# A two-layer decoder step on one core: order of the first loads, a router computed by tokens, and other counts of clock products

**Profiler page.** How to read it: one execution, slowest core, us unless ns; L and a number is a source line. 1 busy time by engine, 2 the same in 40 slices (tenths; PEclk the granted TensorE clock), 3 DMA queues, 4 the chain that set the end, 5 groups by cost and what they waited for, 6 DMA issues and landing times.

```text
span 1388.8 us, 23808 instructions
## 1 busy us (share of the span) xinstructions
PE 1368.5 (99%) x8300; PEld 1260.8 (91%) x8300; DVE 1074.6 (77%) x1593; ACT 824.8 (59%) x1223; POOL 165.8 (12%) x177
## 2 busy tenths in 40 slices
PE   8999999999999999999999999999999999999997
PEld 8998999899999999999988998986888888888886
DVE  5868977966766664456689879756999999999987
ACT  5455558624433333343555586355888888888885
POOL 3100002502000000000000025011121021021010
PEclk9999999999999999999999999999999999999999
DMA  6543244344544444444432454597999999999991
GB/s 236 161 128 96 92 149 140 127 141 147 171 148 139 146 142 142 146 136 144 150 106 92 137 155 133 157 350 264 394 396 394 405 381 375 406 379 372 404 351 57
DMA packets 83401, 298.31 MB, mean 215 GB/s; under 512 B 9584, under 2 KB 10864, under 8 KB 83312
## 3 DMA queue, kind: packets, MB, share of 16 engines
q1 hardware_dynamic: 77472, 277.73, 56.8%
q0 software_dynamic: 5408, 18.72, 4.6%
q10 hardware_dynamic: 432, 0.66, 0.1%
HBM read 285.50 MB, written 11.58 MB: 214 GB/s over the span
## 4 chain that ended last, share of the span: by engine, by line
PE 93%; DVE 5%; ACT 1%; DMA 0%; issue 0%; ACTq 0%; DVEq 0%
PE ps L1441 19%; PE ps L1443 19%; PE ps L1442 19%; PE ps L1736 10%; PE ps L1740 9%; PE ps L1737 9%; DVE wlo L914 1%; PE ps L1542 1%; DVE hs L1146 1%; PE ps L1772 1%; PE ps L1518 1%; PE ps L1558 1%; DVE ig L1133 1%; PE ps L1699 1%; PE ps L1727 0%; DMA raw<-w_mix 0%
## 5 line engine op out<-in xcount | busy, mean ns | idle before, releaser
L914 DVE TENSOR_TENSOR wlo<-raw,whi 128x1024 fp32r<-128x1024 f32 x231 | 288.0, 1248 | 135.1 <-ACT whi L552 128.1
L989 DVE TENSOR_TENSOR mwlo<-mraw,mwhi 128x1024 fp32r<-128x1024 f32 x290 | 343.8, 1221 | 29.9 <-ACT mwhi L552 25.2
L552 ACT ACTIVATE mwhi<-mraw 128x1024 fp32r<-128x1024 f32 x290 | 304.3, 1061 | 61.1 <-PE ps L1740 57.9
L552 ACT ACTIVATE whi<-raw 128x1024 fp32r<-128x1024 f32 (+1 forms) x217 | 227.2, 1048 | 163.2 <-DMA raw<-w_mix 95.9
L1441 PE MATMUL ps<-xuh,whi 128*128 128x336 f32 x576 | 184.3, 320 | 2.6 <-DVE wlo L1003 2.0
L1442 PE MATMUL ps<-xul,whi 128*128 128x336 f32 x576 | 182.6, 317 | 0.0
L1443 PE MATMUL ps<-xuh,wlo 128*128 128x336 f32 x576 | 182.5, 317 | 0.0
L1441 PE MATMUL ps<-xnh,whi 128*128 128x336 f32 (+1 forms) x544 | 174.6, 321 | 0.0
L1443 PE MATMUL ps<-xnh,wlo 128*128 128x336 f32 (+1 forms) x544 | 170.9, 314 | 0.0
L1442 PE MATMUL ps<-xnl,whi 128*128 128x336 f32 (+1 forms) x544 | 170.7, 314 | 0.0
L1736 PE MATMUL ps<-mwhi,xeh 128*128 128x512 f32 x384 | 152.8, 398 | 0.3 <-ACT xeh L552 0.3
(11 more groups left out here) (324 smaller groups left out, 2671.1 us busy)
## 6 DMA issues: line engine op xcount, KB each, us to landing
mraw<-w_moe SPq DMA_DIRECT2D x292, 512.0 KB, 8.2
raw<-w_mix SPq DMA_DIRECT2D x159, 512.0 KB, 3.5
raw<-w_ffn SPq DMA_DIRECT2D x72, 512.0 KB, 3.5
x<-x_in SPq DMA_DIRECT2D x4, 336.0 KB, 5.2
tok_d<-xt POOLq DMA_DIRECT2D x6, 224.0 KB, 4.3
ysum_d<-zero POOLq DMA_DIRECT2D x3, 448.0 KB, 11.0
ysum<-ysum_d POOLq DMA_DIRECT2D x3, 448.0 KB, 10.7
o_y<-nt SPq DMA_DIRECT2D x8, 168.0 KB, 1.9
```

Of the source, the lines that this page charges most:

```text
L552: return nc.scalar.activation(out, in_, ACT.Copy)
L914: v.tensor_tensor(wlo[c % RING][:, :, :], raw[c % RING][:, :].rearrange("p (k n) -> p k n", n=P), f32(whi[c % RING][:, :, :]), ALU.subtrac ...
L989: v.tensor_tensor(mwlo[q % MRING][:, :, :], mraw[q % MRING][:, :].rearrange("p (k n) -> p k n", n=512), f32(mwhi[q % MSPLIT][:, :, :]), AL ...
```

**Old kernel.**

| what | us |
| --- | --- |
| median of 3 runs | 1386.56 (1386.21 to 1388.04) |
| profiled execution, its own time | 1391.63 |
| its span in the profile | 1388.8 |
| TensorE busy in the span | 1368.5 |
| VectorE busy | 1074.6 |
| ScalarE busy | 824.8 |

**Task.**

```python
for l in range(2):
    z = rmsnorm(x, ln_mix[l]) @ w_in[l]            # q, k, v, recurrent x, gate, two merge gates
    att = windowed_attention(q, k, v)               # with sinks
    rec = rglru(conv4(xr)) * gelu(yr)
    x = x + (sigmoid(ga) * (att @ w_att_proj) + sigmoid(gr) * (rec @ w_rec_proj)) @ w_out
    h = rmsnorm(x, ln_ffn[l])
    if l == 0:
        x = x + swiglu(h, w_gate, w_up, w_down)
    else:                                           # top 2 of 8 experts
        logits = h @ w_router + b_router
        x = x + sum(combine[:, e] * swiglu(h, *w_exp[e]) for e in range(8))
y = rmsnorm(x, ln_final)
```

**Patch.** The first loads all go through one queue (except the parameters), in the order raw half 0, feature row 0, raw half 1, feature row 1, the other rows, chunk 1. The first Sqrt of ScalarE stands ahead of the first copies. Chunks 0 and 1 are both split by halves. The router's products take the features as the stationary operand, token third by token third, so that logits come out by tokens and neither copy nor transposes follow. The counts of clock products change from (11, 7, 3, 20) to (11, 10, 4, 16). In the expert loop ScalarE splits two chunks instead of three ahead of the first gathered rows. The last norm works on four quarters instead of two halves.

```diff
-N_WARM = (11, 7, 3, 20)
+N_WARM = (11, 10, 4, 16)
...
         def _(sy):
-            for q in range(4):
+            sy.dma_start(raw[0][:, 0:512], w_mix[0, 0, :, 0:512]).then_inc(raw_half, 16)
+            sy.dma_start(x[:, 0:1, :], x_in[:, 0:1, :]).then_inc(x_first, 16)
+            sy.dma_start(raw[0][:, 512:CH], w_mix[0, 0, :, 512:CH]).then_inc(raw_loaded[0], 16)
+            sy.dma_start(x[:, 1:2, :], x_in[:, 1:2, :]).then_inc(x_loaded[0], 16)
+            for q in range(1, 4):
                 sy.dma_start(x[:, 2 * q:2 * q + 2, :], x_in[:, 2 * q:2 * q + 2, :]).then_inc(x_loaded[q], 16)
             sy.dma_start(raw[1][:, :], w_mix[0, 1]).then_inc(raw_loaded[1], 16)
...
             act.dma_start(par[:, :, :], par_in).then_inc(par_loaded, 16)
-            act.dma_start(raw[0][:, 0:512], w_mix[0, 0, :, 0:512]).then_inc(raw_half, 16)
-            act.dma_start(raw[0][:, 512:CH], w_mix[0, 0, :, 512:CH]).then_inc(raw_loaded[0], 16)
+            act.wait_ge(eps_set, 1)
+            nc.scalar.activation(rms3[:, 0:1], eps[:, :], ACT.Sqrt)
+            first_hi(0, 0)
             high(0, 0)
-            first_hi(0)
             high(0, 1)
-            first_hi(1)
+            first_hi(0, 1)
             for k in range(2, KD):
                 high(0, k)
-            hi(1)
+            first_hi(1, 0)
+            first_hi(1, 1)
...
-            act.wait_ge(eps_set, 1)
-            nc.scalar.activation(rms3[:, 0:1], eps[:, :], ACT.Sqrt)
...
                 if e == 0:
-                    for q in range(N_NEXT, LEAD):
-                        mhi(q, r)
+                    mhi(N_NEXT, r)
+                    mhi(N_NEXT + 1, r)
                     high_rows(0, 0, r)
                     high_rows(0, 1, r)
+                    for q in range(N_NEXT + 2, LEAD):
+                        mhi(q, r)
...
             ve.wait_ge(par_loaded, 16)
+            first_lo(0, 0)
             low(0, 0)
-            first_lo(0)
             low(0, 1)
-            first_lo(1)
+            first_lo(0, 1)
             for k in range(2, KD):
                 low(0, k)
-            lo(1)
+            first_lo(1, 0)
+            first_lo(1, 1)
...
-            ve.wait_ge(router_mm, 1)
-            v.tensor_copy(lgt[0:9, :], ps[7][0:9, 0:T]).then_inc(logits_t, 1)
             ve.wait_ge(rms3_done, 1)
...
-            v.reciprocal(rstd[:, 0:T // 2], esg[:, 0:T // 2]).then_inc(rstd_half, 1)
+            v.reciprocal(rstd[:, 0:T // 4], esg[:, 0:T // 4]).then_inc(rstd_half, 1)
...
+                def by_tokens(features, weights, stop=False):
+
+                    for t in range(NT):
+                        ins = mm(ps[7][0:TR, 9 * t:9 * t + 9], features[:, TR * t:TR * t + TR], weights, start=False, stop=stop and t == NT - 1)
+                    return ins
...
-                    mm(ps[7][0:64, 0:T], wr64[:, k, :], x[:, k, :], start=k == 0, stop=False)
+                    by_tokens(x[:, k, :], wr9[:, k, :])
...
-            mm(ps[7][0:64, 0:T], e64[:, :], ssq[(KD - 1) % 2][:, :], start=False, stop=True).then_inc(router_mm, 1)
-            pe.wait_ge(tok_a, NT)
-            pe.wait_ge(logits_t, 1)
-            for t in range(NT):
-                ins = nc.tensor.transpose(ps[3][0:TR, 9 * t:9 * t + 9], lgt[0:9, TR * t:TR * t + TR], ident[0:9, 0:9])
-            ins.then_inc(logits_mm, 1)
+            by_tokens(ssq[(KD - 1) % 2][:, :], e9[:, :], stop=True).then_inc(logits_mm, 1)
...
-                for h in range(2):
-                    ins = mm(ps[0][64 * h:64 * h + 64, 0:T // 2], ones[:, 0:64], sq[:, k, T // 2 * h:T // 2 * h + T // 2],
+                for h in range(4):
+                    ins = mm(ps[0][32 * h:32 * h + 32, 0:T // 4], ones[:, 0:32], sq[:, k, T // 4 * h:T // 4 * h + T // 4],
                              start=k == 0, stop=k == KD - 1)
...
-            for h in range(2):
-                ins = mm(ps[1][:, T // 2 * h:T // 2 * h + T // 2], ident[:, 64 * h:64 * h + 1].to_broadcast([P, P]), rstd[:, 0:T // 2], start=True, stop=True)
+            for h in range(4):
+                ins = mm(ps[1][:, T // 4 * h:T // 4 * h + T // 4], ident[:, 32 * h:32 * h + 1].to_broadcast([P, P]), rstd[:, 0:T // 4], start=True, stop=True)
```

More of the change, by code:

```diff
@@ L190, in build_step @@
         selt = at("selt", [P, T], F32R, 51712)
-        lgt = at("lgt", [P, T], F32, XC_ + 10752)
-        wr64 = at("wr64", [P, KD, 64], F32, 146432)
-        e64 = at("e64", [P, 64], F32, 148480)
+        wr9 = at("wr9", [P, KD, NE + 1], F32, 146432)
+        e9 = at("e9", [P, NE + 1], F32, 146720)
         beats = at("beats", [P, NT, NE, 2 * NE], F32, 43520)
@@ L254, in build_step @@
         hi_done, lo_done, pe_chunk = sem("hi_done"), sem("lo_done"), sem("pe_chunk")
+        x_first = sem("x_first")
         raw_half, hi_half, lo_half = sem("raw_half"), sem("hi_half"), sem("lo_half")
@@ L283, in build_step @@
         tok_written, zero_set, zero_done = sem("tok_written"), sem("zero_set"), sem("zero_done")
-        router_mm, logits_t, logits_mm = sem("router_mm"), sem("logits_t"), sem("logits_mm")
+        logits_mm = sem("logits_mm")
         rms3_done = sem("rms3_done")
@@ L564, in high @@
                 if n == 0:
-                    act.wait_ge(x_loaded[k // 2], 16)
+                    act.wait_ge(x_loaded[k // 2] if k else x_first, 16)
                     if k == 0:
@@ L583, in root, with first_hi @@
                 nc.scalar.activation(rms[:, :], ps[7][:, 0:T], ACT.Sqrt, bias=eps[:, :], scale=1.0 / D).then_inc(rms_done, 1)
-            def first_hi(h):
-                act.wait_ge(raw_half if h == 0 else raw_loaded[0], 16)
-                copy(whi[0][:, 4 * h:4 * h + 4, :], raw[0][:, 512 * h:512 * h + 512].rearrange("p (k n) -> p k n", n=P))\
+            def first_hi(c, h):
+                act.wait_ge(raw_half if c == 0 and h == 0 else raw_loaded[c], 16)
+                copy(whi[c][:, 4 * h:4 * h + 4, :], raw[c][:, 512 * h:512 * h + 512].rearrange("p (k n) -> p k n", n=P))\
                     .then_inc(hi_half if h == 0 else hi_done, 1)
             act.dma_start(par[:, :, :], par_in).then_inc(par_loaded, 16)
-            act.dma_start(raw[0][:, 0:512], w_mix[0, 0, :, 0:512]).then_inc(raw_half, 16)
-            act.dma_start(raw[0][:, 512:CH], w_mix[0, 0, :, 512:CH]).then_inc(raw_loaded[0], 16)
+            act.wait_ge(eps_set, 1)
+            nc.scalar.activation(rms3[:, 0:1], eps[:, :], ACT.Sqrt)
+            first_hi(0, 0)
             high(0, 0)
-            first_hi(0)
             high(0, 1)
-            first_hi(1)
+            first_hi(0, 1)
             for k in range(2, KD):
                 high(0, k)
-            hi(1)
+            first_hi(1, 0)
+            first_hi(1, 1)
             square(0, 0)
@@ L827, in _ @@
             act.wait_ge(logits_mm, 1)
-            nc.scalar.activation(rms3[0:TR, :], ps[3][0:TR, 0:9 * NT].rearrange("p (t n) -> p t n", n=9)[:, :, 8], ACT.Sqrt,
+            nc.scalar.activation(rms3[0:TR, :], ps[7][0:TR, 0:9 * NT].rearrange("p (t n) -> p t n", n=9)[:, :, 8], ACT.Sqrt,
                                  bias=eps[0:TR, :], scale=1.0 / D).then_inc(rms3_done, 1)
@@ L889, in _ @@
             act.wait_ge(sumsq_done, 4)
-            nc.scalar.activation(esg[:, 0:T // 2], ps[0][:, 0:T // 2], ACT.Sqrt, bias=eps[:, :], scale=1.0 / D).then_inc(rms_done, 1)
+            nc.scalar.activation(esg[:, 0:T // 4], ps[0][:, 0:T // 4], ACT.Sqrt, bias=eps[:, :], scale=1.0 / D).then_inc(rms_done, 1)
         @block.vector
@@ L969, in router_weights @@
             def router_weights():
-                step(v.memset(wr64[:, :, :], 0.0))
-                v.tensor_tensor(wr64[:, :, 0:NE], wrt.rearrange("p (k n) -> p k n", n=NE),
+                step(v.memset(wr9[:, :, :], 0.0))
+                v.tensor_tensor(wr9[:, :, 0:NE], wrt.rearrange("p (k n) -> p k n", n=NE),
                                 gain(3).unsqueeze(2).to_broadcast([P, KD, NE]), ALU.mult).then_inc(router_set, 1)
-                step(v.memset(e64[:, :], 0.0))
-                v.memset(e64[:, NE:NE + 1], 1.0).then_inc(router_set, 1)
+                step(v.memset(e9[:, :], 0.0))
+                v.memset(e9[:, NE:NE + 1], 1.0).then_inc(router_set, 1)
                 order = const("rank")[:, 0:NE]
@@ L998, in mhi_lo, with first_lo @@
                                 ALU.subtract).then_inc(mlo_done, 1)
[L1000 to L1004, removed]
+            def first_lo(c, h):
+                ve.wait_ge(hi_half if h == 0 else hi_done, c + 1)
+                v.tensor_tensor(wlo[c][:, 4 * h:4 * h + 4, :], raw[c][:, 512 * h:512 * h + 512].rearrange("p (k n) -> p k n", n=P),
+                                f32(whi[c][:, 4 * h:4 * h + 4, :]), ALU.subtract).then_inc(lo_half if h == 0 else lo_done, 1)
+            v.memset(eps[:, :], EPS).then_inc(eps_set, 1)
             v.memset(zero[:, :], 0.0).then_inc(zero_set, 1)
-            v.memset(eps[:, :], EPS).then_inc(eps_set, 1)
             ve.wait_ge(par_loaded, 16)
+            first_lo(0, 0)
             low(0, 0)
-            first_lo(0)
```

(32 more changed lines are left out.)

**Predicted.** The prediction took TensorE, busy for 1368.5 of 1388.8 us, to bound the kernel. Gains of 3.2 + 0.2 + 1.4 + 0.3 + 0.2 = 5.3 us gave 1381.3 us, range 1378.4 to 1384.2.

**Outcome.** About level: a run takes 0.37% less time than it did.

The changed kernel took 1382.7 us (median of 8 runs, 1381.68 to 1383.75) against 1387.52 us for the kernel before (8 runs beside it, 1386.21 to 1391.59). The ratio is 0.9963, 95% interval 0.9952 to 0.9974: 0.37% faster, 5.1 us by the ratio and 4.8 us by the medians.

A forecast was written before the change was run, and what follows sets the result against it.

The forecast's parts named there:

- Time saved at the front should reach the end.: Front: TensorE is busy 1368.5 of 1388.8 us, so an earlier start there should shorten the whole kernel.
- without gaps from 10 us on: TensorE after the front: its work was taken to run with no gaps from 10 us to the end.
- 3.2 us for the front: Front: first product at about 6.2 us instead of 7.96, chunk 1 ending near 15 instead of 19.1; 3.2 us gained.
- the half clock from 10 to 16 us: Front: granted clock 0.50 before; expected chunk times assume 1.00, though a dip may return for a while.
- the saved logit copy and transposes: Router: the copy (0.49 us) and three transposes go, but ScalarE's token copies hide nearly all; 0.2 us gained.
- the router's own products: Router: its products on TensorE give perhaps 0.3 us.
- TensorE held until 956.2 us: Before the experts: 20 last clock products hold TensorE until 956.2 us, though gathered rows are there at about 954.
- four fewer give 1.4: Before the experts: four last clock products fewer, at some 0.36 us each, give 1.4 us.
- the gather's 4.4 us: Before the experts: gathered rows, issued at 949.53, take 4.4 us to landing.
- the last norm's halved reciprocal: End: quarters halve a reciprocal of 1.20 us; 0.6 us gained.
- its extra products: End: sixteen more products of two passes and twice the spreading products give 0.4 us back.

**Why the forecast of 1381.3 us came near, with its parts in other places.**

**The cause.** The time fell by 4.8 us by the medians (1387.52 to 1382.7), 5.1 by the ratio (3.6 to 6.7) because TensorE got shorter work or an earlier start in three places, of which by the traces the router is the largest and the front the second. The router by tokens shortens the stretch from its first product to ScalarE's square root of its squared sums (the root) from 32.87 to 30.40 us, 2.47 us: every execution with the old router shows 32.87 or 32.88, the two with the new router and the new counts of clock products 30.40 (with the new router alone it was 31.12: three of its steps were longer, and in one of them TensorE waited 0.20 us for ScalarE's token copies). The new front brings the product of the first squared sums from 24.2-24.6 us to 22.1-22.6, about 1.9 us, with a deep fall of the clock left out. The last norm gives 0.4 where its last products run at the upper clock. Fewer last clock products, which only keep TensorE busy until the gathered rows land, give 0.8 us when timed alone, which is not told from zero; from the gather's issue to the experts' first product it is 4.4 to 5.8 us with 16 of them in four traces (mean 5.1) and 4.4 to 6.7 with 20 in four others (mean 5.8). These add to about 5.6 us. Timed on the kernel before, the front alone took 2.1 us off (0.7 to 3.3) and the router alone 1.9 (0.6 to 3.3), so the times alone do not rank the two.

**"Time saved at the front should reach the end."** It does: the first product came 2.10 us earlier, the first layer's squared sums 3.38 us in the profiled pair, and the offset of the two traces was still 3.27 us at 232 us. TensorE's work was not without gaps from 10 us on, as the forecast had it: in both traces it waits 2.4 us for VectorE in the first layer's recurrence; VectorE was earlier by as much, so the saving went through. But the forecast took 3.2 us for the front, and this term was too large. It read the half clock from 10 to 16 us of one trace as the rule. With the front of before, other executions had a granted clock of 0.74, 0.81 and 0.86 there, and one with four more warming products 1.00; all of them reached the squared sums at 24.2 to 24.6 us, since at full clock TensorE waited for VectorE's rests. The kernel with the four more products kept the clock up there in its trace and did not get faster (ratio 1.0001). So, apart from such deep falls, the front's gain is the earlier and better ordered data, not the clock. What ends last there has changed too: in two of three traces with the new front TensorE waited 0.12 and 0.32 us for GpSimd's last addition to the squared sums (1.96 us long), and in the third, where that addition took 0.91 us, it did not wait and reached them at 22.07. The Trainium skill says that the number of slow products at a kernel's start differs between runs of the same kernel ("TensorE: Matmul & The Clock Gate", Part 1: The HAM clock gate); the traces agree: with the front of before the same 22 products of zeros at the start took 4.52 to 5.07 us. The slow stretch behind TensorE's wait from 6.0 to 7.9 us differs too, with 0.50 to 0.86 from 10 to 16 us in the same code.

**The forecast held the saved logit copy and transposes to be nearly all hidden (0.2), and the router's own products to give perhaps 0.3.** The first half held: ScalarE's token copies still lead up to the root (1.57 us of copies from 936.12, the root at 937.57), and only 0.26 us of copy, transposes and hand-overs came out. The second half was the step that failed: 2.2 us came out of the router's products, 1.7 of it in the six steps between the chunks of the output projection (4.69 us each before, 4.39 to 4.46 after) and 0.5 behind the last chunk. In one such step the time from a chunk's last product to the next chunk's first fell from 1.24 to 0.94 us. Part of this is work (two passes over 336 columns against six over 9); with it went the stretches of 0.19 and 0.52 us in which the weight queue waited on "issue" around the products with 64 weight columns, the second for the most part under these products. The Trainium skill says that changing the tiling mode drains TensorE ("TensorEngine Tiling (Array Packing)", Tiling Modes). The waits around 64-column weights and their absence at 112 columns agree with that, but no run separates it from the length of the products.

**The forecast had TensorE held until 956.2 us by the last clock products, so that four fewer give 1.4.** The hold was real, and the reading of the gather's 4.4 us too: in the changed kernel the rows are there 4.33 us after their issue, as the 16 products end, and with the old router put back, where the 16 ran at the upper level, TensorE waits 1.22 us for them. The size depends on the clock in this very stretch: 20 products took 7.51, 7.46, 6.38 and 4.79 us in four executions, 16 took 6.68, 6.61, 5.46 and 3.90. At the upper level even 20 end before or with the gather, and then fewer give nothing. The kernel before with 16 instead of 20 was 0.8 us faster, with an interval around zero.

**The forecast had the last norm's halved reciprocal give 0.6 and its extra products take 0.4 back.** The reciprocal gave 0.52 (1.20 to 0.68), the smaller root 0.07. The squared-sum products did not get longer: 64 records took 1.54 us where 32 took 2.50, of which the chain gained 0.1, as the root then waits for ScalarE's table load (its end 1372.04, the root 1372.05). The spread, the products that bring the result to all partitions, cost 0.28 more (0.84 to 1.12). Net 0.4 instead of 0.2, in two traces of three: with the old router put back the spread ran at a granted clock of 0.50 and took 2.00 us, and from the first squared-sum product to the end it was 11.85 us there, against 11.4 before and 11.0 in the two.

**The sum.** It came near by luck: the front and the last clock products were set about 1.9 us too high together, the router 2.0 too low.

**What stays open.** The changed kernel with its old router was 4.4 us faster than before (2.8 to 6.1), with its old front 4.2 (2.5 to 5.8). Both undoings cost less than the same part gained alone; the intervals allow that the parts add up, and equally that the 10 and 4 clock products ahead of the mask help to hold the clock. No run tried those two counts alone, and the traces do not show such a help: the last clock products took 0.24, 0.34 and 0.41 us each behind 10 and 4, and 0.24 to 0.42 behind 7 and 3. The changed order of ScalarE's splits in the expert loop was not tried alone either; from the experts' first product to the last norm it is 421.2 to 421.3 us in all eight traces, with either order.

**What to carry to other kernels.**

One trace of a clock that falls is one draw: before a term is taken from a half-clock stretch, ask what the next limit at full clock is, here VectorE's rests. Small products wedged between large ones are to be priced with the gaps on both sides of them, over all their repetitions; six steps of 0.3 us, and 0.5 us behind them, were worth more here than the 0.26 us of the serial tail that catches the eye. A change whose parts are worth 2 us each cannot be read off one pair of traces that differ by 8.

**What the runs showed that was not expected.**

- The granted clock fell after TensorE's 2.4 us of waiting in the first layer's recurrence in some executions and not in others: 0.72 from 268 to 274 us in the trace before, 1.00 in the changed kernel's, behind the same wait. The offset of the two traces grew there from 3.27 to 4.85 us, though nothing was changed; in the second layer it was the changed kernel's turn (0.57 from 857 to 861 us), and the offset went back to 3.31 us. Each such fall cost about 1.5 us and stood in three of the eight traces: 46.9 to 47.0 us against 45.4 in the first layer, 78.9 to 79.0 against 77.4 in the second, between the same instructions. The 544 us between these two stretches agree to 0.1 us in all eight.
- Four groups of 32 weight columns ran side by side: 64 products of 84 columns in 1.54 us, 24 ns each, where 32 of 168 columns, two groups side by side, took 78 ns each; the four products of a round start within 20 ns and last 236 ns each. The Trainium skill has it that different tiles can execute in parallel ("TensorEngine Tiling (Array Packing)", Tiling Modes), and the trace agrees.
